# Moving a store, a weight load and one mixed row in a gather-heavy hybrid decoder layer

**Trace summary.** One profiled execution on the slowest core, in us unless ns is written; L12 is line 12 of the kernel. 1 busy time (PEld: TensorE's weight loads), 2 busy tenths in 40 slices (PEclk: granted clock), 3 DMA queues, 4 the chain that ended last, 5 costly groups with the idle time before them and its releaser, 6 DMA issues.

```text
span 2998.1 us, 38647 instructions
## 1 busy us (share of the span) xinstructions
PE 2310.6 (77%) x12494; PEld 866.9 (29%) x12494; DVE 1947.2 (65%) x4630; ACT 1208.4 (40%) x3566; POOL 1271.3 (42%) x1092
## 2 busy tenths in 40 slices
PE   7997899989998647767776678666866777666765
PEld 4573454323443214211331124111421133111111
DVE  1247988865679726875588656865687558854554
ACT  3225666544443414333433443334333343333333
POOL 0003343434333424554445544554446445555553
PEclk9999999989999779876996689678986798677676
DMA  6167999999999999999999999999999999999997
GB/s 247 50 222 304 406 417 383 416 425 414 425 422 365 382 419 378 426 426 426 426 426 427 425 418 426 427 426 413 426 426 425 416 414 426 426 422 427 426 426 312
DMA packets 174489, 1179.88 MB, mean 394 GB/s; under 512 B 19121, under 2 KB 20546, under 8 KB 41938
## 3 DMA queue, kind: packets, MB, share of 16 engines
q0 software_dynamic: 147456, 1073.81, 85.8%
q1 hardware_dynamic: 26114, 100.99, 8.6%
q10 hardware_dynamic: 720, 2.62, 0.2%
HBM read 1165.81 MB, written 11.53 MB: 393 GB/s over the span
## 4 chain that ended last, share of the span: by engine, by line
DMA 45%; PE 30%; DVE 8%; issue 8%; ACT 4%; POOL 2%; SPq 2%; POOLq 0%; ACTq 0%; DVEq 0%
DMA rows<-in_peer_uv,idx_cur 41%; PE bank L888 11%; PE bank L563 9%; DVE rows L1573 4%; PE bank L836 3%; PE bank L812 3%; POOL rows L543 2%; SPq L508 1%; DMA out_dram<-h_ring 1%; ACT diag L1157 1%; ACT coef L1152 1%; DMA wrv_h<-in_wrv 1%; DVE topi L1446 1%; ACT acts L1150 1%; PE bank L853 1%
## 5 line engine op out<-in xcount | busy, mean ns | idle before, releaser
L543 POOL DMA_INDIRECT rows<-in_peer_uv,idx_cur x1024 | 1242.0, 1213 | 1493.7 <-PE bank L888 1131.0
L888 PE MATMUL bank<-rows,diag 64*64 64x512 f32 x7984 | 1370.1, 772 | 633.3 <-ACT diag L1157 613.0
L1573 DVE SCALAR_TENSOR_TENSOR rows<-rows,xn_cur 128x1024 f32<-128x1024 f32 x1024 | 1251.5, 1223 | 785.2 <-DMA rows<-in_peer_uv,idx_cur 782.8
L1150 ACT ACTIVATE acts<-dots 128x1 f32<-128x1 f32 x1024 | 207.1, 202 | 1418.6 <-DVE rows L1573 1404.6
L888 PEld LDWEIGHTS bank<-rows,diag 64*64 64x64 f32 x7984 | 273.0, 156 | 1594.1 <-issue 1581.6
L1157 ACT ACTIVATE diag<-cst,coef 128x64 f32<-128x64 f32 x998 | 346.9, 348 | 93.6 <-ACT coef L1152 1.1
L1152 ACT ACTIVATE coef<-acts,g_cur 128x1 f32<-128x1 f32 x1024 | 301.5, 294 | 33.2
L836 PEld LDWEIGHTS bank<-xT_b,w_q 128*128 128x128 f32 x1280 | 151.0, 194 | 66.5 <-issue 58.4
L836 PE MATMUL bank<-xT_b,w_q 128*128 128x128 f32 x1280 | 166.2, 284 | 0.0
L528 POOL COPY idx_cur<-idx_next 128x16 uint32<-128x16 uint32 x64 | 29.1, 454 | 205.7 <-DVE idx_next L1524 205.3
L836 PEld LDWEIGHTS bank<-xT_b,stream 128*128 128x128 f32 x768 | 89.0, 192 | 29.9 <-issue 27.8
(11 more groups left out here) (231 smaller groups left out, 1799.6 us busy)
## 6 DMA issues: line engine op xcount, KB each, us to landing
stream<-in_peer_w_q SPq DMA_DIRECT2D x48, 512.0 KB, 7.7
rows<-in_peer_uv,idx_cur POOLq DMA_INDIRECT x1024, 14.7
stream<-in_w_out SPq DMA_DIRECT2D x24, 512.0 KB, 9.0
w_q<-in_peer_w_q SPq DMA_DIRECT2D x4, 2048.0 KB, 58.7
xrow<-in_x SPq DMA_DIRECT2D x8, 512.0 KB, 12.2
h_ring<-in_x SPq DMA_DIRECT2D x8, 512.0 KB, 8.0
out_dram<-h_ring SPq DMA_DIRECT2D x8, 512.0 KB
w_out<-in_w_out SPq DMA_DIRECT2D x1, 4096.0 KB, 38.9
```

What stands on the lines that cost most here:

```text
L543: pool.indirect_dma_start(out=rows[:, n % RR, :], out_offset=None, in_=io["peer_uv"], in_offset=bass.IndirectOffsetOnAxis(ap=idx_cur[:, n: ...
L888: product = mm(o_ps[r][HALF * i:HALF * (i + 1), :], diag[toks, n % DR, :], rows[toks, n % RR, D + BANK * i:D + BANK * (i + 1)], start=(n = ...
L1150: A(acts[:, one], dots[:, one], ACT.Gelu).then_inc(sem["gelu"], 1)
L1573: V.scalar_tensor_tensor(rows[:, n % RR, 0:D], rows[:, n % RR, 0:D], 1.0, xn_cur[:], ALU.mult, ALU.mult, accum_out=dots[:, n:n + 1]).then_ ...
```

**Timings so far.**

| what | value |
|---|---|
| time, median of 3 runs | 2998.04 us (2996.18 to 2999.74) |
| profiled execution: its own time, its span | 3000.74 us, 2998.1 us |
| busy PE, DVE, ACT, POOL | 77%, 65%, 40%, 42% |
| chain that ended last | DMA 45%, PE 30%, DVE 8%, issue 8% |
| the gathers (L543), their DMA queue | 1024 of 14.7 us to landing, 1073.81 MB |
| DMA mean over the span | 394 GB/s, 1179.88 MB |
| DMA in the slices from 1199 to 2923 us | 413 to 427 GB/s |

**Computes.**

```python
h = concatenate([pad, meta, x])                    # 48 + 16 + 1024 rows of 1024
proj = rmsnorm(h) @ w_in                           # GLA q k v g a, retention q k v g
o_gla = head_rmsnorm(gla_chunked(...)) * silu(gg)
o_ret = head_layernorm(retention_chunked(...)) * silu(rg)
h = h + concatenate([o_gla, o_ret]) @ w_out

xn = rmsnorm(h)
q = (xn @ w_q).reshape(t, 8, 2, 128)
s_top, i_top = top_k(einsum('thcd,hcnd->thcn', q, subkeys), 16)
best, pos = top_k(s_top[:, :, 0, :, None] + s_top[:, :, 1, None, :], 16)
g = softmax(best)                                  # idx: 8 x 16 experts of 16384 for each token
coef = g * gelu(einsum('td,thkd->thk', xn, u[idx]))
h = h + einsum('thk,thkd->td', coef, v[idx])
out = rmsnorm(h)
```

**Modification.** Tile 1's store and tile 3's residual load (in expert tile 2) are issued by ScalarE at slots 8 and 13 instead of SyncE after the weights. w_out is loaded in tile 1 as soon as the last projection with the retention value weights is done, and a quarter of w_q after the last gate projection. The first of the six late retention tiles takes 14 slots, the other five start at slot 15.5; the slots of the mixing, projection, query and search steps move in tiles 0 and 1. At the end of the head stage retention's last steps come before GLA's; the mixed row of the second tile is written straight into xn_next; the gather of row 6 waits for the attention product, row 7's for the mixed row.

```diff
@@ -48,11 +48,13 @@
 LAST_ORDER = ("ggg" "rrrr" "gggg" "rrrr" "q" "g" "qqqqqqqq" "ggg" "qq" "g" "q" "r" "qqqqqqqq" "r" "q"
               "qssqssrqssqssrqssqssqssq" "e" "p" "q" "g" "r" "s" "gg" "ss" "g" "s" "g" "s" "r"
               "ss" "gg" "s" "r" "g" "r" "g")
-TAIL_OF_ACT = {0: "gr", 1: "r", 2: "gr"}
-TAIL_OF_DVE = {0: "r", 1: "gr", 2: "g", 3: "r"}
+TAIL_OF_ACT = {0: "r", 1: "gr", 2: "r", 4: "g"}
+TAIL_OF_DVE = {0: "r", 1: "r", 2: "gr", 5: "g"}
+STORE_AT, RESIDUAL_AT = 8, 13
 FIRST_SEARCH, FIRST_EXP, FIRST_PUBLISH = (2, 50), {7: 1, 24: 2, 43: 3}, {12: 1, 31: 2, 51: 3}
 GLA_AT = (0, 0.7, 1.4, 3, 3.3, 4.3, 5.3, 7, 7.3, 8.3, 9.3, 10, 11, 12, 13, 14, 14.5, 15, 16, 17.5, 18.3, 19, 20)
 RET_AT = (0, 1, 2, 3, 4, 5, 6, 7, 8, 9, 10, 10.5, 11, 14, 15, 17.5, 18.5, 19, 20)
+RET_FIRST = (0, 0.7, 1.4, 2, 2.7, 3.4, 4, 4.7, 5.4, 6, 6.7, 7.3, 8, 10, 11, 12.5, 13, 13.5, 14)
 ACT_BEHIND, DVE_BEHIND, SP_BEHIND = 2, 3, 4
 
 
@@ -98,20 +100,21 @@
     return {n: steps * (i + 1) // len(slots) - steps * i // len(slots) for i, n in enumerate(slots)}
 
 
-def paced(steps, tiles, last):
-
-    period = (last - steps[-1]) / (tiles - 1)
-    return dict(Counter(int(period * t + at) for t in range(tiles) for at in steps))
+def paced(steps, tiles, last, first=0):
+
+    period = (last - first - steps[-1]) / (tiles - 1)
+    return Counter(int(first + period * t + at) for t in range(tiles) for at in steps)
 
 
 STEADY = Ahead(mix=8, out=range(12, 20), residual=(21, 25), root=26, norm=30, rows=31, query=range(35, 67, 2),
                score=range(45, 77, 8), search={n: 1 for n in range(52, 110)}, exp=106, publish=range(111, 123, 3))
-WITH_GLA = Ahead(mix=4, out=range(8, 24, 2), residual=(26, 27), root=28, norm=30, rows=32,
-                 query=[*range(36, 52, 2), *range(58, 74, 2)], score=(54, 55, 76, 77), search=spread(57, range(57, 115)),
-                 exp=117, publish=range(119, 127, 2), streamed=True, mixing=paced(GLA_AT, TILES - EARLY, 121), behind=2)
-WITH_RET = Ahead(mix=26, out=range(28, 44, 2), residual=(46, 47), root=48, norm=50, rows=52,
-                 query=[*range(56, 72, 2), *range(77, 93, 2)], score=(74, 75, 95, 96), search=spread(57, range(77, 121)),
-                 exp=122, publish=range(124, 128), streamed=True, mixing=paced(RET_AT, TILES - EARLY, 121), behind=2)
+WITH_GLA = Ahead(mix=8, out=range(11, 27, 2), residual=(28, 29), root=30, norm=32, rows=34,
+                 query=[*range(38, 54, 2), *range(60, 76, 2)], score=(56, 57, 78, 79), search=spread(57, range(59, 116)),
+                 exp=118, publish=range(119, 127, 2), streamed=True, mixing=paced(GLA_AT, TILES - EARLY, 121), behind=2)
+WITH_RET = Ahead(mix=20, out=range(22, 38, 2), residual=(40, 41), root=42, norm=44, rows=46,
+                 query=[*range(50, 66, 2), *range(71, 87, 2)], score=(68, 69, 89, 90), search=spread(57, range(71, 119)),
+                 exp=120, publish=range(121, 125), streamed=True,
+                 mixing=Counter(int(n) for n in RET_FIRST) + paced(RET_AT, TILES - EARLY - 1, 121, first=15.5), behind=2)
 
 ADDED, ADD_BEHIND = range(6, 58, 2), 2
 ADD_AT, FINAL_ROOT_AT, FINAL_NORM_AT = 0, 3, 6
@@ -126,6 +129,11 @@
 
     slot = t * SLOTS + n
     return slot + 1 - sum(1 for k in ADDED if k <= slot)
+
+
+def stored_until(t):
+
+    return 16 * (t - (t >= EARLY))
 
 
 def landings(t, n):
@@ -432,8 +440,10 @@
         for i, n in enumerate(("ret_norm_gain", "ret_norm_bias")):
             sp.dma_start(m["hg_again"][:, i, :], io[n][0:1, :].to_broadcast([P, DV])).then_inc(sem["hg_again_in"], 16)
         keep_rows(3)
-        store_gla(2)
-        store_ret(2)
+
+        def load_queries(g):
+            sp.dma_start(w_q[:, 4 * g:4 * g + 4], io["peer_w_q"].rearrange("n p (k c) -> p n k c", c=P)[:, 4 * g:4 * g + 4])\
+                .then_inc(sem["w_q_in"], 16)
 
         def streaming(T, n, at):
             for c in range(CHUNK_BUFS, CHUNKS):
@@ -442,9 +452,7 @@
                     load_chunk(T, c)
 
         sp.wait_ge(sem["cur"], 1)
-        sp.wait_ge(sem["mixed_g_out"], 32)
-        sp.wait_ge(sem["mixed_r_out"], 32)
-        load_mixed(1)
+        sp.wait_ge(sem["mixed_r"], EARLY)
         load_residual(1)
         for c in range(CHUNK_BUFS):
             load_chunk(1, c)
@@ -482,7 +490,7 @@
         for c in range(CHUNK_BUFS):
             load_chunk(2, c)
         sp.wait_ge(sem["cur"], 2)
-        sp.wait_ge(sem["mixed_g_out"], 16 * (EARLY + 1))
+        sp.wait_ge(sem["mixed_g_out"], stored_until(EARLY + 1))
         load_mixed_gla(EARLY)
         store(0)
         sp.wait_ge(sem["stored"], 16)
@@ -495,21 +503,24 @@
                 done += 1
                 if k == 12 and t + 2 <= TILES:
                     load_rows(t + 2)
+                if k == 8 and t == TILES:
+                    sp.wait_ge(sem["rv_ps"], TILES + 1)
+                    sp.dma_start(w_out[:], io["w_out"][0].rearrange("(k p) n -> p k n", p=P)).then_inc(sem["w_out_in"], 16)
+                if k == 12 and t == TILES:
+                    sp.wait_ge(sem["rg_ps"], TILES)
+                    load_queries(0)
                 if k == RET_STEPS - 1:
                     store_ret(t)
         assert done == RET_STEPS * (TILES - EARLY)
 
-        sp.wait_ge(sem["rg_ps"], TILES)
-        sp.dma_start(w_out[:], io["w_out"][0].rearrange("(k p) n -> p k n", p=P)).then_inc(sem["w_out_in"], 16)
-        sp.wait_ge(sem["mixed_r_out"], 16 * TILES)
+        sp.wait_ge(sem["mixed_r_out"], stored_until(TILES))
         name, count = chunk_read(2, CHUNKS - 1)
         sp.wait_ge(sem[name], count)
-        for g in range(4):
-            sp.dma_start(w_q[:, 4 * g:4 * g + 4], io["peer_w_q"].rearrange("n p (k c) -> p n k c", c=P)[:, 4 * g:4 * g + 4])\
-                .then_inc(sem["w_q_in"], 16)
+        for g in range(1, 4):
+            load_queries(g)
         sp.dma_start(skT[:], io["subkeys_T"].rearrange("d (n j) -> d n j", j=NK)).then_inc(sem["sk_in"], 16)
 
-        for t in range(EARLY, TILES - 1):
+        for t in range(EARLY + 1, TILES - 1):
             store(t - 1)
             sp.wait_ge(sem["stored"], 16 * t)
             load_residual(t + 1)
@@ -531,7 +542,9 @@
         def gather(t, n, first=False):
             if first and n < RR:
                 pool.wait_ge(sem["rg_ps"], EARLY)
-                if n >= 6:
+                if n == 6:
+                    pool.wait_ge(sem["or_ps"], 2 * EARLY)
+                if n == 7:
                     pool.wait_ge(sem["mixed_r"], EARLY)
             else:
                 before = last_use(n)
@@ -795,9 +808,14 @@
             yield
 
         def transpose_mixed(T, streamed=False):
-            pe.wait_ge(sem["mixed_in"], 16 * (T + 1))
-            if streamed and T == EARLY:
+            if streamed and T == 1:
+                pe.wait_ge(sem["mixed_g"], EARLY)
+                pe.wait_ge(sem["mixed_r"], EARLY)
+            elif streamed and T == EARLY:
+                pe.wait_ge(sem["mixed_in"], 16 * T)
                 pe.wait_ge(sem["mixed_here"], 1)
+            else:
+                pe.wait_ge(sem["mixed_in"], 16 * max(T, 1))
             transpose_into(transposed_ps(streamed), xn_next, "oT_ps")
 
         def project_out(T, k, streamed=False):
@@ -1010,7 +1028,8 @@
             yield
             if not meta:
                 if t > 1:
-                    act.wait_ge(sem["mixed_g_out"], 16 * (t - 1))
+                    act.wait_ge(sem["mixed_g"], t - 1)
+                    act.wait_ge(sem["mixed_g_out"], stored_until(t - 1))
                 for e in range(2):
                     act.wait_ge(sem["og_ps"], 2 * t + e - 1)
                     A(o_g[:, :, e, :], att_ps[e][:, 0:256].rearrange("p (a d) -> p a d", a=PAIRS), ACT.Copy).then_inc(sem["o_g"], 1)
@@ -1037,7 +1056,7 @@
             if not meta:
                 act.wait_ge(sem["kv_r_ps"], t)
             if t == EARLY + 1:
-                act.wait_ge(sem["mixed_g_out"], 16 * TILES)
+                act.wait_ge(sem["mixed_g_out"], stored_until(TILES))
             A(r["v"][:], two[1][:], ACT.Copy).then_inc(sem["rv"], 1)
             yield
             yield
@@ -1136,6 +1155,14 @@
             act.wait_ge(sem["cur"], t)
             act.dma_start(xn_next[:].unsqueeze(1), mixed.rearrange("t p d -> p t d")[:, bass.ds(t, 1), :])\
                 .then_inc(sem["mixed_in"], 16)
+
+        def store(t):
+            act.wait_ge(sem["y"], t + 1)
+            act.dma_start(out[0, P * t:P * (t + 1), :], h_ring[:, t % HR, :]).then_inc(sem["stored"], 16)
+
+        def load_residual(t):
+            act.wait_ge(sem["stored"], 16 * (t - HR + 1))
+            act.dma_start(h_ring[:, t % HR, :], io["x"][0, P * t:P * (t + 1), :]).then_inc(sem["x_again"], 16)
 
         def tile(t, at=None, mixing=None, first=False):
             if at is not None and not at.streamed:
@@ -1157,6 +1184,10 @@
                     A(diag[:, n % DR, :], fold, ACT.Copy, scale=coef[:, one]).then_inc(sem["diag"], 1)
                 if n == FINAL_ROOT_AT and not first:
```

(12 more changed lines are left out.)

**Estimate beforehand.** The prediction took the kernel to be bound for most of its time by its DMA engines, at about 426 GB/s. Its terms, 9 + 4 + 8 = 21 us, gave 2977 us, with 2967 to 2989 us in 8 of 10 cases.

**After the run.** The kernel now needs 0.75% less time.

The changed kernel took 2976.56 us (2971.86 to 2977.32, 4 runs) beside 2998.17 us of the kernel before (2996.18 to 2999.74): 21.6 us less, a ratio of 0.9925 (95% interval 0.9908 to 0.9942). The profiled execution was the quickest of the four, 2971.86 us, while that of before was one of its slower ones, 3000.74 us; the difference between the two traces, 28.9 us of span, is thus larger than that of the medians.

What follows compares the result with a forecast made beforehand.

Steps and rivals of the forecast that it cites:

- The start of tile 0: Start of tile 0: earlier gathers and the mixed row on chip recover not quite half of 21.3 us, 9 us.
- the missing 21.3 us: Tile 0's start: two slices at 118 and 281 GB/s lack 9.1 MB against 426 GB/s, or 21.3 us.
- Tile 2's store and residual on ScalarE's queue: Tile 2: store at slot 8 and residual at slot 13 win 8 us of an 8.9 us hole.
- the hole behind the weights: Tile 2, 1120 to 1140 us: engines at 236 GB/s after the weights have landed, a cost of 8.9 us.
- The early weights and the new slots of tile 1: End of tile 1: w_out, a quarter of w_q and the spread search win 4 us of 6.3 us lacking.
- one hole: End of tile 1: engines at 359 and 358 GB/s, 2.7 MB or 6.3 us lacking.
- the first term: Start of tile 0, counted as 9 us.
- the third: End of tile 1, early weights and spread search, counted as 4 us; the prediction lists it second.
- The forecast's strongest way to the other side: Tile 1: tighter first retention tile and earlier weights delay gathers, losing the 21 us and a little more, 3001 us.

**Why the total was right and two of its three terms were not.**

The main cause is shown: the kernel is bound by its DMA engines, and the change fills stretches in which they moved too little. The start of tile 0 is the largest part: 14.6 us alone, with the engines at 206 and 410 GB/s in the two slices from 220 to 260 us where they had moved 118 and 281. That the forecast of 21 us met the 21.6 us measured is in part luck, as the errors of two terms cancelled. The parts:

- **The start of tile 0** (rows 6 and 7 gathered earlier, retention's last steps first, the mixed row kept on chip): forecast 9 us, measured 14.6 us, 2984.74 against 2999.31 us. This term was sized too small. The reasoning was that VectorE's pace lets only half of the missing 21.3 us be recovered. For the whole change that comes near in the window from 220 to 260 us: the engines' shortfall against 426 GB/s went from 21.3 us to 20 us x 208 GB/s + 20 us x 12 GB/s = 4.4 MB, 10.3 us, 11 us less. But the earlier gathers don't win that by themselves. The step that failed is the mixed row's: TensorE's wait of 6.2 us for the row that came back from DRAM was read off the profile and then given no price. With the earlier gathers but the row still through DRAM the kernel took 2993.94 us, only 5.6 us less than the 2999.55 us before: the detour grew to 20.4 us behind the gathers, TensorE stood for 11.2 us and freed no rows, and the next loads on SyncE's queue waited too. Keeping the row on chip is worth the other 9 us, of which some 2.5 us are the 1 MB that is no longer moved (an estimate at 426 GB/s).
- **Tile 2's store and residual on ScalarE's queue**: forecast 8 us, measured 7.6 us, 2991.75 against 2999.31 us. The step that priced it by the hole behind the weights (236 GB/s for 20 us) and not by VectorE's wait of 24.6 us was right. While VectorE waited, the engines were busy with the weights, which had to be moved in any case; only when these had landed and the row ring stood full did the engines go idle. With the store moved, the same 20 us ran at 425 GB/s.
- **The early weights and the new slots of tile 1**: forecast 4 us, measured 2 us at most. With both taken back the kernel took 2976.47 us, with both in place 2974.38 us beside it, and the two ranges overlap (2974.74 to 2977.67 and 2972.72 to 2977.34); in the first session the changed kernel took 2976.56 us. The step that failed is that both were counted into one hole as if they helped each other. Either fills the end of tile 1: the early weights alone made the kernel 6.5 us faster (2969.95 against 2976.47 us; 6.0 us when each is set against the kernel before of its own session). The new slots alone made nothing (2977.12 us), as they raised the end of tile 1 (386 to 422 GB/s from 980 to 1020 us) but the engines fell from 418 to 400 GB/s from 820 to 900 us. Why they fell there stays open. Together the room is there only once, and the slots' price stays.

The sum 14.6 + 7.6 = 22.2 us agrees with 23.4 us measured for these two parts together, and the whole was 21.6 us in one session and 25.5 in another. The forecast of 21 us hit it because the first term was 5.6 us too low and the third at least 2 us too high. The forecast's strongest way to the other side, a delay in tile 1 by the new slots and the early weights that eats up the gain, named a real cost, but one of 4 to 7 us by the slots, against the 29.4 us that the change with the old slots of tile 1 gained.

**What to carry to other kernels.**

In a kernel bound by its DMA engines, price each part by the bytes the engines don't move for lack of it, stretch by stretch, and not by the waits of the other engines; a wait of 24.6 us, during most of which the engines stayed full, was worth only 7.6 us, the hole behind it. Two moves that fill the same room are worth it once: measure them apart, as one of them may carry a price elsewhere (here the kernel without the new slots was the fastest, 2969.95 us). And when gathers are brought forward, look at every small round trip through DRAM beside them, as it will now queue behind them.

**What was not expected of the hardware.**

- The trip of one mixed row (512 KB out and in again) took from 245.15 to 265.53 us with the gathers running beside it, 20.4 us; in the kernel before, when the engines were mostly idle from 220 us to its start (118 GB/s from 220 to 240 us), it took from 240.08 us, its first store, to 249.58 us, 9.5 us, although its second store went out only at 244.29 us.
- In the kernel with the start of tile 0 alone, SyncE's queue was held for 39.16 us by the issue of four loads of 2 MB and for 12.73 us by that of the keys, so that a store issued behind them started late as well as landing late. Of the changed kernel's three loads of w_q together the issue took 1.47 us, with fewer bytes ahead of them.
- The changed kernel spread over 2971.86 to 2977.34 us in nine runs, and two of its traces differ in tile 1, 390.1 and 394.0 us, with the same program. The cause stays open.
